# A fused hybrid layer on one core: two gate-weight loads, splits and the LRU recurrence moved to other places of the engines' orders

## The chip, the core and the metric
One core of a Trainium2 chip runs the whole layer in one launch. Its engines (TensorE, VectorE, ScalarE, GpSimd, and SyncE, which only issues DMAs) each run their own instruction list in order and meet only through semaphores: an instruction that waits holds back everything behind it on its engine. The metric is the device time of one execution in microseconds (us), shown as a median.

## The reference
A layer on `x` (2048 tokens, width 1024, float32) with four branches, cut to what matters here:

```python
y_sb   = stick_breaking_attention(q_sb, k_sb, v_sb) * silu(g_sb)
y_pool = multiscale_pool(u_pool, w_pool, pool_scale) * silu(g_pool)
y_lru  = rg_lru(u_lru, ...) * silu(g_lru)
y_xa   = memory_cross_attention(q_xa, mem, w_mem_kv) * silu(g_xa)
merged = sum(sigmoid(merge[n]) * (branch[n] @ w_branch[n]) for n in range(4))
out    = layer_norm(ALPHA * x + merged @ w_out, ln_g, ln_b)

def rg_lru(u, ...):                    # what the change touches
    xc = causal_conv(u, 4 taps) + conv_b
    r, i = sigmoid(xc @ w_rg + b_rg), sigmoid(xc @ w_ig + b_ig)
    log_a = -8 * r * softplus(-lru_L)
    a, b = exp(log_a), sqrt(-expm1(2 * log_a)) * (i * xc)
    h[t] = a[t] * h[t-1] + b[t]        # over all tokens
```

## The kernel before
**Tiling.** The tokens run in two halves of 1024. Everything is kept with channels on the 128 partitions and tokens along the free dimension. Each float32 operand of a projection is split into a high part rounded to the matmul's format (a cast on ScalarE, names ending in H) and a low part (a subtraction, names ending in L), and a product is three matmuls (`pass3`, lines 685 to 687).

**Pairs and pieces.** The input projection is cut into 36 pairs of 128-column weight tiles per half, and one pair is computed by a seven-product scheme (Strassen-like) over 14 pieces of six matmuls, two pieces a product. Every engine has its own `pair(g, hooks)`: for i in 0 to 13 it runs `piece(g, i)`, its own share of the pair, and then what `hooks[i]` holds (on TensorE the hook runs ahead of the piece). The order of the work on each engine is thus written out by hand. The shares:

- SyncE loads the raw weights: RAW[1] of pair g+1 at piece 1 (`load_w`; it waits for `t_lo`, the WL2 of pair g), RAW[0] of g+2 at 12.
- ScalarE: WH2 and the second WHS of its own pair at 0, PSUM copies at 1, 3, 7 and 11 (`shared`, after products 1, 2, 4 and 6; the first to the fourth copy here), WH1 of the next pair at 5, its first WHS at 9, or at 7 in the LRU stage.
- VectorE: WL2 at 1, sums of PSUM into the result at 5, 9, 11 and 13 (`summed`; the first to the fourth sum), and in the LRU stage the first WLS of the next pair at 9 (line 1565); else its WL1 at 6.
- GpSimd: second WLS of its own pair at 1, the four sums of raw weights SR for the next pair at 4, 7, 9 and 11 (the SR of 9 needs product 5), and the first WLS at 9, or in the LRU stage WL1 at 10.
- TensorE waits at piece 0 for WL1; at 2 for the first WLS, the third sum of the pair before and its copies; at 4 for its fourth sum; at 6, 8 and 10 for this pair's first, second and third copy (at 8 also for the second WLS); at 12 for WL2 and the first sum.

**Stages of a half.** Attention (its pairs are interleaved with the attention steps), merge 0, pool (4 pairs), merge 1, LRU (4 pairs, one a head; `LRU0` + h), merge 2, cross attention (4 pairs), merge 3, output projection and norm. A merge has four pairs for the gates, then after its pairs 1, 2 and 3 a part of the product of the branch with its weights (`branch`), for which YH/YL (`split_y`, `rest_y`) and BH/BL (`split_b`, `rest_b`) must be ready.

**The LRU stage.** In pair h, ScalarE computes the first tap of head h (`first_tap`, hook 9), VectorE the other three (`convolve`, 9), ScalarE XCH (`convolved`, 11), VectorE XCL (13). In pair h+1 TensorE puts `gates(h)`, 12 matmuls, ahead of piece 5; ScalarE applies the tanh to them (`gate_values(h)`, 5), then `decays(h)` (11) and `root(h)` behind it; VectorE `variance(h)` (11). The scan itself is VectorE's `recur(h)`, seven instructions (lines 1857 to 1865), in hook 1 of pair h+2. `gate_values(h)` overwrites what `recur(h-1)` reads and waits for it. The gate weights of head h (WGR, split to WGH on ScalarE and WGL on GpSimd) are loaded and split in pair h.

Of the kernel before, what the change touches and what calls it, by code (L numbers as in the profile page):

```python
# [20 lines left out]
HEADS = 4  # L21
# [59 lines left out]
def wait_if(engine, semaphore, count):  # L81
    if count > 0:
        engine.wait_ge(semaphore, count)
# [50 lines left out]
def build(nc, xt, xrow, memt, w8, w4, wgate, wpool, prm, cst, ln_g, ln_b, out):  # L134
    with ExitStack() as ctx:
# [190 lines left out]
        def f_count(half, n, f=FT):  # L326

            return (half * NB + n) * FT + f
# [44 lines left out]
        def _(sp):  # L373
# [124 lines left out]

            def load_gate_weights(half, h):
                hh = half * HEADS + h  # L500
                wait_if(sp, gates_done, 2 * hh)
                wait_if(sp, gw_lo, hh)
                sp.wait_ge(branch_done, f_count(half, 1))
                sp.dma_start(WGR[:].rearrange("p r n -> p (r n)"), wgate[h]).then_inc(gw_in, 16)

            def load_memory_keys(half, h):
# [112 lines left out]
            for half in range(HALVES):  # L619
# [19 lines left out]
                for n, first in enumerate((POOL0, LRU0, XA0)):  # L639
                    for h in range(HEADS):  # L640
                        hooks = {5: lambda: load_gate_weights(half, h)} if n == 1 else {}
                        if n == 2 and h:
                            hooks = {0: lambda: load_memory_keys(half, h), 13: lambda: load_memory_values(half, h)}
                        pair(g0 + first + h, hooks)
                    merge(half, n + 1)
# [343 lines left out]
        def _(act):  # L989
# [274 lines left out]
            def merge(half, n, after={}):  # L1264
# [6 lines left out]
                if n == 2:  # L1271
                    hooks = {3: lambda: (gate(g0, 1), split_y(half, n, (2, 3))),
                             7: lambda: (split_b(half, n, 0), split_b(half, n, 1))}
                else:
                    split_b(half, n, 0)
                    split_b(half, n, 1)
                    hooks = {3: lambda: (gate(g0, 1), split_y(half, n))}
                hooks[11] = lambda: gate(g0 + 1, 0)
# [35 lines left out]


            def split_gate_weights(half, h):
                hh = half * HEADS + h
                act.wait_ge(gw_in, 16 * (hh + 1))
                wait_if(act, gates_done, 2 * hh)
                nc.scalar.copy(WGH[:], WGR[:]).then_inc(gw_hi, 1)  # L1320
# [22 lines left out]
            def gate_values(half, h):  # L1343
                hh = half * HEADS + h
                if h:
                    table(SET_EXP_TANH)
                    act.wait_ge(y_f, y_count(half, 2, h))
                else:
                    for f in (6, 7):
                        wait_kept(act, half, 1, f)  # L1350
# [44 lines left out]
            for half in range(HALVES):  # L1395
# [30 lines left out]
                merge(half, 1, {1: lambda: (pooled(half, HEADS - 1), pool_silu(half, HEADS - 1))})  # L1426

                for h in range(HEADS):
                    hooks = {8: lambda: split_gate_weights(half, h), 9: lambda: first_tap(half, h),
                             11: lambda: convolved(half, h)}  # L1430
                    if h:
                        hooks[5] = lambda: gate_values(half, h - 1)
                        hooks[11] = lambda: (decays(half, h - 1), convolved(half, h), root(half, h - 1))
                    pair(g0 + LRU0 + h, hooks)
# [59 lines left out]
        def _(dve):  # L1494
# [262 lines left out]
            def merge(half, n, after={}):  # L1757
                g0 = half * PAIRS + (M0, M1, M2, M3)[n]
                if n:
                    pair(g0, after)  # L1760
                hooks = {5: lambda: rest_y(half, n)}
                if n == 2:
                    hooks = {1: lambda: recur(half, HEADS - 1), 5: lambda: rest_y(half, n, (2, 3))}
                pair(g0 + 1, hooks)
                for i in range(2, 4):
# [183 lines left out]
            for half in range(HALVES):  # L1949
# [43 lines left out]
                for h in range(HEADS):  # L1993
                    hooks = {9: lambda: convolve(half, h), 13: lambda: convolved(half, h)}
                    if h:
                        hooks[11] = lambda: (silu(half, 2, h - 1, LG[(h - 1) % 2][:]), variance(half, h - 1))
                    if h > 1:
                        hooks[1] = lambda: recur(half, h - 2)
                    pair(g0 + LRU0 + h, hooks)
                merge(half, 2, {1: lambda: recur(half, HEADS - 2),  # L2000
                                11: lambda: (silu(half, 2, HEADS - 1, LG[(HEADS - 1) % 2][:]),
                                             variance(half, HEADS - 1)),
                                13: lambda: rest_y(half, 2, (0, 1))})

# [39 lines left out]
        def _(pool):  # L2044
# [87 lines left out]
            def merge(half, n, after={}):  # L2132
                g0 = half * PAIRS + (M0, M1, M2, M3)[n]
                if n:
                    pair(g0, after)
                if n == 2:
                    pair(g0 + 1, {11: lambda: (rest_b(half, n, 0), rest_b(half, n, 1))})
                else:
                    rest_b(half, n, 0)
                    rest_b(half, n, 1)  # L2140
                    pair(g0 + 1)
                for i in range(2, 4):
# [41 lines left out]
            for half in range(HALVES):  # L2184
# [11 lines left out]
                for h in range(HEADS):  # L2196
                    pair(g0 + LRU0 + h, {11: lambda: split_gate_weights(half, h)})
                merge(half, 2)
# [75 lines left out]
```

## Time and profile before

| | us |
|---|---|
| median of 2 runs (2504.87 to 2505.86) | 2505.36 |
| the profiled execution's own time | 2504.87 |
| its span in the profile | 2503.0 |

The profile lists for each engine its busy time and its instructions in order with start, duration, and, in brackets, how long the engine had been idle before and what released it. Names are the program's tile names; tiles that share memory can show under each other's name (the result tiles GT of a merge mostly show as ST). PE is TensorE, DVE VectorE, ACT ScalarE, POOL GpSimd, SPq the DMA issues of SyncE. The granted clock is TensorE's, as a share of full speed.

### The profile page before, as it was taken

What the parts mean: (1) busy time and instruction counts of PE and PEld (TensorE: products, weight loads), DVE (VectorE), ACT (ScalarE), POOL (GpSimd) and SP (SyncE); (2) the same over time, 40 slices, a digit from 0 to 9 for tenths busy, and PEclk for the clock granted to TensorE, in tenths of its full rate; (3) what the DMA queues carried; (4) which work ended last, traced back from release to release, by engine and by line L of the source; (5) the groups of instructions that cost most, each with busy time, mean ns of one, the idle gap of its engine ahead of it and who ended that gap; (6) DMA issues with size and microseconds to landing.
All of it is one profiled execution on the core that took longest, in us unless ns stands there. A gap on an engine that the chain in (4) does not pass through costs nothing.

```text
span 2503.0 us, 29935 instructions
## 1 busy us (share of the span) xinstructions
PE 2413.2 (96%) x10448; PEld 1926.4 (77%) x10448; DVE 1587.0 (63%) x1994; ACT 1154.8 (46%) x1803; POOL 1214.1 (49%) x759
## 2 busy tenths in 40 slices
PE   8999999999888999999899999999999988999998
PEld 5877778888767888887677777678888767888887
DVE  6677752954675465468887777832864675465566
ACT  4566642342474244322577677742342474244320
POOL 1566643754454344434655555543854454344431
PEclk9999999999999999999999999999999989999999
DMA  5434232134113312372333333222124113312252
GB/s 215 139 123 122 89 101 89 51 101 142 50 45 109 125 56 82 101 277 76 125 98 102 92 120 101 69 87 89 51 93 143 57 45 102 132 55 82 94 194 84
DMA packets 129253, 257.08 MB, mean 103 GB/s; under 512 B 12880, under 2 KB 74320, under 8 KB 128080
## 3 DMA queue, kind: packets, MB, share of 16 engines
q1 hardware_dynamic: 127664, 250.45, 30.5%
q10 hardware_dynamic: 1440, 4.72, 0.6%
q8 instruction: 84, 1.38, 0.2%
q14 instruction: 65, 0.53, 0.1%
HBM read 196.92 MB, written 58.20 MB: 102 GB/s over the span
## 4 chain that ended last, share of the span: by engine, by line
PE 82%; DVE 8%; issue 5%; ACT 3%; POOL 2%; DMA 0%; DVEq 0%; POOLq 0%; ACTq 0%; SPq 0%
PE J L685 17%; PE J L686 16%; PE J L687 16%; PE Z L852 7%; PE OB L822 4%; PE ACC L852 3%; PE OB L852 3%; PE Z L685 1%; PE Z L686 1%; PE Z L687 1%; PE ACC L800 1%; PE ACC L802 1%; PE ACC L810 1%; PE ACC L812 1%; DVE LR L1858 1%
## 5 line engine op out<-in xcount | busy, mean ns | idle before, releaser
L685 PE MATMUL J<-XBH,WHS 128*128 128x512 f32 x1152 | 460.0, 399 | 47.2 <-ACT ST L1076 22.5
L686 PE MATMUL J<-XBL,WHS 128*128 128x512 f32 x1152 | 456.1, 396 | 0.0
L687 PE MATMUL J<-XBH,WLS 128*128 128x512 f32 x1152 | 455.7, 396 | 0.0
L2068 POOL TENSOR_TENSOR WLS<-SR,WHS 128x1024 fp32r<-128x1024 f32 x132 | 354.5, 2685 | 202.7 <-ACT WHS L1008 195.0
L685 PE MATMUL J<-XBH,WH 128*128 128x512 f32 x864 | 348.5, 403 | 12.4 <-DVE XBL L1512 8.7
L686 PE MATMUL J<-XBL,WH 128*128 128x512 f32 x864 | 338.9, 392 | 0.0
L687 PE MATMUL J<-XBH,WL 128*128 128x512 f32 x864 | 338.2, 391 | 0.0
L685 PEld LDWEIGHTS J<-XBH,WHS 128*128 128x128 f32 x1152 | 220.2, 191 | 100.1 <-ACT ST L1076 24.7
L2105 POOL TENSOR_TENSOR PLO<-PF,PHI 128x512 fp32r<-128x512 f32 (+3 forms) x160 | 197.6, 1235 | 136.6 <-DVE PHI L1698 133.2
L687 PEld LDWEIGHTS J<-XBH,WLS 128*128 128x128 f32 x1152 | 220.8, 192 | 47.5
L1545 DVE TENSOR_TENSOR ST<-J,ST 128x512 f32<-128x512 f32 x160 | 109.6, 687 | 232.0 <-PE J L687 176.3
L686 PEld LDWEIGHTS J<-XBL,WHS 128*128 128x128 f32 x1152 | 220.9, 192 | 45.2
L2061 POOL TENSOR_TENSOR SR<-RAW 128x512 f32<-128x512 f32 x71 | 106.6, 1501 | 269.8 <-DMA RAW<-w 241.5
L685 PEld LDWEIGHTS J<-XBH,WH 128*128 128x128 f32 x864 | 164.2, 190 | 53.2 <-DVE XBL L1512 11.7
L2123 POOL TENSOR_TENSOR BL<-BRAW,BH 128x512 fp32r<-128x512 f32 x64 | 85.8, 1347 | 234.4 <-ACT BH L1241 234.4
L1008 ACT CAST WHS<-SR 128x1024 fp32r<-128x1024 f32 x144 | 151.4, 1051 | 90.5 <-POOL SR L2061 83.4
L686 PEld LDWEIGHTS J<-XBL,WH 128*128 128x128 f32 x864 | 164.2, 190 | 36.6 <-issue 4.1
L687 PEld LDWEIGHTS J<-XBH,WL 128*128 128x128 f32 x864 | 163.6, 189 | 35.1
L2061 POOL TENSOR_TENSOR SR<-SR,RAW 128x512 f32<-128x512 f32 x71 | 107.8, 1518 | 109.7 <-PE J L687 105.6
L1076 ACT COPY ST<-J 128x512 f32<-128x512 f32 x160 | 93.0, 583 | 134.3 <-PE J L687 134.2
L1681 DVE SCALAR_TENSOR_TENSOR ARG<-ACC,ARG 128x512 f32<-128x512 f32 (+3 forms) x160 | 97.1, 607 | 89.5 <-PE ACC L802 89.2
L822 PE MATMUL OB<-W,VR 128*128 128x512 f32 (+3 forms) x320 | 141.5, 527 | 0.4 <-DVE Y L1704 0.4
(341 smaller groups left out, 5125.7 us busy)
## 6 DMA issues: line engine op xcount, KB each, us to landing
RAW<-w SPq DMA_DIRECT2D x144, 512.0 KB, 3.7
pk_m<-MB SPq DMA_DIRECT2D x56, 512.0 KB, 5.2
MB<-pk_m SPq DMA_DIRECT2D x48, 512.0 KB, 4.1
KR<-pk_k SPq DMA_DIRECT2D x160, 128.0 KB, 2.1
BRAW<-w SPq DMA_DIRECT2D x64, 256.0 KB, 4.9
VR<-pk_v SPq DMA_DIRECT2D x160, 64.0 KB, 2.0
XRAW<-xt SPq DMA_DIRECT2D x8, 1024.0 KB, 13.1
OR<-w SPq DMA_DIRECT2D x16, 512.0 KB, 7.4
```

Of the source, the lines that this page charges most:

```text
L685: nc.tensor.matmul(to, wh, xh, start=first, stop=True, skip_group_check=True)
L686: nc.tensor.matmul(to, wh, xl, start=False, stop=True, skip_group_check=True)
L687: return nc.tensor.matmul(to, wl, xh, start=False, stop=True, skip_group_check=True)
L822: nc.tensor.matmul(OB[:, a:C], VR[gs % NV][:], W[gs % 2][:, a:C], start=first, stop=end, skip_group_check=True).then_inc(pv_done, 1)
L852: mm = nc.tensor.matmul(BR[p][c][:], w[p][:, k, :], y[k][:, c * C:(c + 1) * C], start=(k == 0 and m == 0), stop=(k == KB - 1 and m == 2))
L1008: nc.scalar.copy(WHS[:, k, :], SR[:, k, :]).then_inc(w_hi, 1)
L1076: nc.scalar.copy(dest(g)[p][:, c * C:(c + 1) * C], J[(g + bank) % 2][:]).then_inc(cp_done, 1)
L1545: V_.tensor_tensor(d, bank[:], d, ALU.add).then_inc(ad_done, 1)
L1681: V_.scalar_tensor_tensor(g, ACC[:, a:C], -1.0, g, ALU.mult, ALU.add).then_inc(arg_done, 1)
L2061: G_.tensor_tensor(SR[:, 4 * j:4 * j + 4], a, b, op).then_inc(s_raw, 1)
L2068: G_.tensor_tensor(WLS[:, k, :], SR[:, k, :], WHS[:, k, :].bitcast(F32), ALU.subtract).then_inc(s_lo, 1)
L2105: G_.tensor_tensor(PLO[gs % 3][:, a:C], PF[gs % 2][:, a:C], PHI[gs % 3][:, a:C].bitcast(F32), ALU.subtract).then_inc(p_lo, 1)
```

## The change
ScalarE instead of SyncE issues the load of WGR: ahead of the LRU pairs for head 0, in hook 7 for the others. ScalarE's WGH stays in hook 8 for head 0 and goes into hook 11, behind `decays`, for heads 1 to 3; GpSimd's WGL goes from hook 11 to hook 8 for all four. VectorE's `recur(h-1)` goes from hook 1 of pair h+1 to hook 13 of pair h, and the last one from merge 2's pair 1 to hook 13 of its pair 0. In `gate_values` the wait for `recur` stands ahead of the table load. In merge 2, GpSimd's first two `rest_b` go from hook 11 of pair 1 to ahead of that pair. In all merges ScalarE's `gate(g0, 1)` goes from hook 3 of pair 1 to hook 1, and `split_y` with it except in merge 2; VectorE's `rest_y` goes from hook 5 to hook 4.

```diff
--- before.py
+++ after.py
@@ -495,13 +495,6 @@
                 for j in (f + 2, f + 3):
                     if n and j < FT:
                         load_merged(half, n, j)
-
-            def load_gate_weights(half, h):
-                hh = half * HEADS + h
-                wait_if(sp, gates_done, 2 * hh)
-                wait_if(sp, gw_lo, hh)
-                sp.wait_ge(branch_done, f_count(half, 1))
-                sp.dma_start(WGR[:].rearrange("p r n -> p (r n)"), wgate[h]).then_inc(gw_in, 16)
 
             def load_memory_keys(half, h):
 
@@ -638,7 +631,7 @@
                 merge(half, 0)
                 for n, first in enumerate((POOL0, LRU0, XA0)):
                     for h in range(HEADS):
-                        hooks = {5: lambda: load_gate_weights(half, h)} if n == 1 else {}
+                        hooks = {}
                         if n == 2 and h:
                             hooks = {0: lambda: load_memory_keys(half, h), 13: lambda: load_memory_values(half, h)}
                         pair(g0 + first + h, hooks)
@@ -1269,12 +1262,12 @@
                     table(SET_EXP_TANH)
                 gate(g0, 0)
                 if n == 2:
-                    hooks = {3: lambda: (gate(g0, 1), split_y(half, n, (2, 3))),
+                    hooks = {1: lambda: gate(g0, 1), 3: lambda: split_y(half, n, (2, 3)),
                              7: lambda: (split_b(half, n, 0), split_b(half, n, 1))}
                 else:
                     split_b(half, n, 0)
                     split_b(half, n, 1)
-                    hooks = {3: lambda: (gate(g0, 1), split_y(half, n))}
+                    hooks = {1: lambda: (gate(g0, 1), split_y(half, n))}
                 hooks[11] = lambda: gate(g0 + 1, 0)
                 pair(g0 + 1, hooks)
                 for i in range(2, 4):
@@ -1313,10 +1306,16 @@
                 silu_of(half, 1, h, half * PAIRS + POOL0 + h, PG[h % 2][:])
 
 
+            def gate_weights(half, h):
+                hh = half * HEADS + h
+                wait_if(act, gates_done, 2 * hh)
+                wait_if(act, gw_lo, hh)
+                act.wait_ge(branch_done, f_count(half, 1))
+                act.dma_start(WGR[:].rearrange("p r n -> p (r n)"), wgate[h]).then_inc(gw_in, 16)
+
             def split_gate_weights(half, h):
                 hh = half * HEADS + h
                 act.wait_ge(gw_in, 16 * (hh + 1))
-                wait_if(act, gates_done, 2 * hh)
                 nc.scalar.copy(WGH[:], WGR[:]).then_inc(gw_hi, 1)
 
             def first_tap(half, h):
@@ -1342,9 +1341,9 @@
 
             def gate_values(half, h):
                 hh = half * HEADS + h
+                act.wait_ge(y_f, y_count(half, 2, h))
                 if h:
                     table(SET_EXP_TANH)
-                    act.wait_ge(y_f, y_count(half, 2, h))
                 else:
                     for f in (6, 7):
                         wait_kept(act, half, 1, f)
@@ -1425,12 +1424,16 @@
                          {3: lambda: load_pool_weights(half), 10: lambda: pool_weights(half)})
                 merge(half, 1, {1: lambda: (pooled(half, HEADS - 1), pool_silu(half, HEADS - 1))})
 
+                gate_weights(half, 0)
                 for h in range(HEADS):
                     hooks = {8: lambda: split_gate_weights(half, h), 9: lambda: first_tap(half, h),
                              11: lambda: convolved(half, h)}
                     if h:
                         hooks[5] = lambda: gate_values(half, h - 1)
-                        hooks[11] = lambda: (decays(half, h - 1), convolved(half, h), root(half, h - 1))
+                        hooks[7] = lambda: gate_weights(half, h)
+                        hooks[11] = lambda: (decays(half, h - 1), split_gate_weights(half, h), convolved(half, h),
+                                             root(half, h - 1))
+                        del hooks[8]
                     pair(g0 + LRU0 + h, hooks)
                 merge(half, 2, {5: lambda: gate_values(half, HEADS - 1), 9: lambda: decays(half, HEADS - 1),
                                 12: lambda: (split_y(half, 2, (0, 1)), root(half, HEADS - 1))})
@@ -1758,10 +1761,7 @@
                 g0 = half * PAIRS + (M0, M1, M2, M3)[n]
                 if n:
                     pair(g0, after)
-                hooks = {5: lambda: rest_y(half, n)}
-                if n == 2:
-                    hooks = {1: lambda: recur(half, HEADS - 1), 5: lambda: rest_y(half, n, (2, 3))}
-                pair(g0 + 1, hooks)
+                pair(g0 + 1, {4: lambda: rest_y(half, n, (2, 3) if n == 2 else range(KB))})
                 for i in range(2, 4):
                     for f in (2 * i - 4, 2 * i - 3):
                         gated(half, n, f)
@@ -1994,13 +1994,11 @@
                     hooks = {9: lambda: convolve(half, h), 13: lambda: convolved(half, h)}
                     if h:
                         hooks[11] = lambda: (silu(half, 2, h - 1, LG[(h - 1) % 2][:]), variance(half, h - 1))
-                    if h > 1:
-                        hooks[1] = lambda: recur(half, h - 2)
+                        hooks[13] = lambda: (convolved(half, h), recur(half, h - 1))
                     pair(g0 + LRU0 + h, hooks)
-                merge(half, 2, {1: lambda: recur(half, HEADS - 2),
-                                11: lambda: (silu(half, 2, HEADS - 1, LG[(HEADS - 1) % 2][:]),
+                merge(half, 2, {11: lambda: (silu(half, 2, HEADS - 1, LG[(HEADS - 1) % 2][:]),
                                              variance(half, HEADS - 1)),
-                                13: lambda: rest_y(half, 2, (0, 1))})
+                                13: lambda: (rest_y(half, 2, (0, 1)), recur(half, HEADS - 1))})
 
                 def hooks_of(h):
 
@@ -2133,12 +2131,9 @@
                 g0 = half * PAIRS + (M0, M1, M2, M3)[n]
                 if n:
                     pair(g0, after)
-                if n == 2:
-                    pair(g0 + 1, {11: lambda: (rest_b(half, n, 0), rest_b(half, n, 1))})
-                else:
-                    rest_b(half, n, 0)
-                    rest_b(half, n, 1)
-                    pair(g0 + 1)
+                rest_b(half, n, 0)
+                rest_b(half, n, 1)
+                pair(g0 + 1)
                 for i in range(2, 4):
                     rest_b(half, n, 2 * i - 2)
                     rest_b(half, n, 2 * i - 1)
@@ -2194,7 +2189,7 @@
                 merge(half, 1, {1: lambda: pooled(half, HEADS - 1)})
 
                 for h in range(HEADS):
-                    pair(g0 + LRU0 + h, {11: lambda: split_gate_weights(half, h)})
+                    pair(g0 + LRU0 + h, {8: lambda: split_gate_weights(half, h)})
                 merge(half, 2)
 
                 for h in range(HEADS):
```

## Rows read from the trace of the kernel before

**Rows 1.** The page, part 1: busy us (share of the span) xinstructions of each engine.
```profile
PE 2413.2 (96%) x10448; PEld 1926.4 (77%) x10448; DVE 1587.0 (63%) x1994; ACT 1154.8 (46%) x1803; POOL 1214.1 (49%) x759
```

**Rows 2.** Stretches: length; PE, PEld, DVE, ACT, POOL busy; clock, DMA share, GB/s.
```profile
621.00:781.00 160.00, 137.72 (x555) 110.92 (x554) 112.26 (x94) 92.96 (x119) 77.69 (x41) 0.91 0.17 54
1937.00:2096.00 159.00, 135.91 (x553) 109.55 (x551) 111.16 (x94) 92.91 (x119) 77.70 (x40) 0.92 0.17 55
781.00:1100.00 319.00, 318.54 (x1454) 260.93 (x1454) 173.78 (x207) 116.46 (x193) 133.40 (x74) 1.00 0.35 117
772.00:776.00 4.00, 3.35 (x8) 2.68 (x9) 2.35 (x3) 2.58 (x5) 1.34 (x1) 0.50 0.27 110
```

**Rows 3.** Timeline of TensorE: start us, us, engine, line, operation, [idle before].
```profile
645.70 0.76 PE L685 MATMUL J<-XBH,WHS 128*128 128x512 f32 x1 [2.65 <-issue]
...
671.89 0.47 PE L685 MATMUL J<-XBH,WHS 128*128 128x512 f32 x1 [2.66 <-issue]
...
717.06 0.76 PE L685 MATMUL J<-XBH,WHS 128*128 128x512 f32 x1 [3.65 <-ACT LU L1076]
...
744.36 0.74 PE L685 MATMUL J<-XBH,WHS 128*128 128x512 f32 x1 [3.61 <-ACT ST L1076]
...
772.64 0.79 PE L685 MATMUL J<-XBH,WHS 128*128 128x512 f32 x1 [7.34 <-ACT ST L1076]
...
780.98 0.62 PE L852 MATMUL Z<-YH,BH 128*128 128x512 f32 x2
...
791.88 0.39 PE L685 MATMUL J<-XBH,WH 128*128 128x512 f32 x1
```

**Rows 4.** Timeline of VectorE; last, line 1565: count, duration ns min/median/max, first and last start.
```profile
671.10 0.68 DVE L1545 TENSOR_TENSOR LG<-J,LG 128x512 f32<-128x512 f32 x1
...
675.71 0.69 DVE L1569 TENSOR_TENSOR WL<-RAW,WH 128x512 fp32r<-128x512 f32 x1
...
686.70 0.68 DVE L1545 TENSOR_TENSOR LU<-J,LU 128x512 f32<-128x512 f32 x1
...
L1565 DVE TENSOR_TENSOR WLS<-SR,WHS x12: 1219/2422/3352, 20.5 to 2034.4; 128x1024 fp32r<-128x1024 f32 x12
```

**Rows 5.** Timelines of ScalarE (716 to 728 us) and GpSimd (661 to 780 us).
```profile
716.87 1.08 ACT L1008 CAST WHS<-SR 128x1024 fp32r<-128x1024 f32 x1
717.82 0.44 ACT L1320 CAST WGH<-WGR 128x256 fp32r<-128x256 f32 x1
...
718.50 1.24 ACT L1334 ACTIVATE XC<-LU,PRM 128x1024 f32<-128x1024 f32 x1
...
722.20 1.06 ACT L1123 ACTIVATE Y<-LG 128x1024 f32<-128x1024 f32 x1
...
726.72 1.03 ACT L1341 CAST XCH<-XC 128x1024 fp32r<-128x1024 f32 x1
727.77 1.28 ACT L991 ACT_TABLE_LOAD   x1
...
661.21 1.29 POOL L2061 TENSOR_TENSOR SR<-RAW,SR 128x512 f32<-128x512 f32 x1 [1.43 <-PE J L687]
...
707.89 1.81 POOL L2061 TENSOR_TENSOR SR<-RAW 128x512 f32<-128x512 f32 x1 [0.43 <-DMA RAW<-w]
...
723.49 1.72 POOL L2166 TENSOR_TENSOR WGL<-WGR,WGH 128x256 fp32r<-128x256 f32 x1
...
758.39 3.08 POOL L2068 TENSOR_TENSOR WLS<-SR,WHS 128x1024 fp32r<-128x1024 f32 x1 [8.00 <-ACT WHS L1008]
...
779.52 2.55 POOL L2123 TENSOR_TENSOR BL<-BRAW,BH 128x512 fp32r<-128x512 f32 x2
```

**Rows 6.** The page, part 6: DMA issues, KB each, median us from issue to landing.
```profile
RAW<-w SPq DMA_DIRECT2D x144, 512.0 KB, 3.7
```

**Rows 7.** Timeline of ScalarE in merge 0 of the first half.
```profile
324.39 0.59 ACT L1076 COPY GT<-J 128x512 f32<-128x512 f32 x1
...
325.83 3.88 ACT L1257 CAST YH<-Y 128x1024 fp32r<-128x1024 f32 x4
```

## Prediction
> **What bounds it now.** I read the busy times first: TensorE works 96% of the span [rows 1], so only its gaps and its clock can be won or lost, unless the change makes new gaps. The waits of TensorE put most of them in the LRU stage, so I looked at stretches [rows 2]. In 621 to 781 us and again in 1937 to 2096 us TensorE is busy for 138 and 136 us at a mean granted clock of 0.91 and 0.92; in the 319 us after the first, 318.5 us at 1.00. Each LRU stage therefore has about 22 us of gaps, and the lower clock behind them costs some 12 more: 48 matmuls take 10.9 us (780.98 to 791.88) [rows 3], 0.227 us each, while after the gap of 7.34 us the 24 up to 780.98 took 8.34 instead of 5.44, 2.9 too many, with the clock granted at 0.50, the lower level of 1.2 GHz, in the first four [rows 2, 3].
>
> The gaps [rows 3] name three causes. At 645.70 and 671.89 piece 2 waits for VectorE's third sum of the pair before, which stands behind the convolution. At 717.06 and 744.36 piece 10 waits for ScalarE's third PSUM copy, which stands behind `gate_values`, which waits for `recur`. At 772.64 the same copy stands behind `split_y` and the last `recur`. These three engines, one waiting for the other in a fixed order, set the pace: a pair takes 27.3 us (717.06 to 744.36) where its 96 matmuls need 21.8.
>
> **Edit 1: GpSimd's weight split at 8 instead of 11, ScalarE's WGH behind `decays`.** In pair 0 WGH is ready at piece 8, and WGL, 1.7 us [rows 5], is only put ahead of the third SR: that SR, VectorE's WLS, the convolution and the third sum come 1.7 us later, and so does TensorE, since it already waits for that sum. In pairs 1 to 3 it is another matter. GpSimd now waits behind piece 8 for a WGH that ScalarE makes in its hook 11, after product 6, the fourth copy and the four activations of `decays`. Behind GpSimd's wait are the third SR and WL1; VectorE's WLS and convolution need that SR, TensorE's next pair needs WL1 at piece 0 and the third sum at piece 2. Before, this SR started as soon as product 5 was made. The queued part is long: from the start of the third SR (661.21) to that of the third sum (671.10) it is 9.9 us [rows 4, 5], plus 0.8 until TensorE starts (671.89) [rows 3].
>
> In this stretch WLS (two SBUF inputs) runs beside GpSimd's WL1. Its 12 executions last from 1.22 to 3.35 us [rows 4], and 9.9 us holds the long form. If VectorE got in first, some 2.1 us less in each of four pairs, 17 us in both halves, would be the bound. The Trainium skill, "SBUF — State Buffer", section "SBUF: two separate sides", says that the port pair is an exclusive lock, taken by whichever of a GpSimd op and a VectorE op with two SBUF inputs starts first. By that rule both lengths are possible and the order of start decides; the long form is what its order "GpSimd first" gives.
>
> **Edit 2: `recur(h-1)` at 13, before the next pair's WL2.** Removed: VectorE's WL2 (0.6 us, 675.71) [rows 4] and its wait for ScalarE's WH2 no longer stand before it, so a `recur` may start 0.6 to 1.3 us sooner, the last one about 2 us. Added: WL2 now comes after `recur`, whose 10.4 us end at 686.70 [rows 4]. WL2 itself is needed by TensorE only at piece 12, but SyncE's reload of RAW[1] waits for it, and then come landing, 3.7 us [rows 6], two SR sums of 1.3 each (the contended 1.8 [rows 5] is the upper bound), and ScalarE's WHS, 1.0. So the next pair's weights, ready before product 5 until now, become late. `table` after instead of before the wait exposes 1.3 us [rows 5] and cancels the earlier `recur` at piece 10.
>
> **Edit 3: WGR's load from SyncE to ScalarE.** The issue costs ScalarE nothing to 0.4 us (no row of this load there; the nearest are the other issues on its queue, which no wait here names); I take 0. A late landing is covered by first tap, copy and `decays`, 6.6 us [rows 5], against 3.7 for a load four times as large [rows 6]. In pair 0 ScalarE waits for the last branch of merge 1 before WH2 and WHS; it still has 2.7 us for 1.6 us of work before its first copy, cost 0. If this cover were gone, the loss would be the landing, 3.7.
>
> **The new cycle** runs through no matmul gap at all: third sum, silu, variance, fourth sum, XCL, `recur`, WL2 15.6 (671.10 to 686.70) [rows 4]; landing 3.7; two SR 2.6; WHS 1.0; first tap 1.6; fourth copy 0.5; `decays` 4.5 (722.20 to 726.72); WGH 0.4 [rows 5]; WGL 1.7; third SR to third sum 9.9. Sum 41.5, and 0.8 for eight handovers of 0.1: 42.3 against 27.3, so 15.0 us more for each of the two pairs that begin with a full cycle. TensorE's own path, with a lower clock behind each new gap, is shorter, so the clock adds nothing here.
>
> Pair 1 has no `recur`, so nothing holds its weights. Its piece 2 starts at 647.4 (1.7 late). 60 matmuls (13.6) and 1.7 of low clock give product 5 at 662.7, product 6 at 665.4; copy, `decays`, WGH, WGL, 9.9 and 0.8 give 683.2, with handovers 683.6, against 671.89. The first two pairs lose 11.7.
>
> **Edit 4: merge 2.** `recur(3)` moves before its pair 1, and GpSimd's `rest_b` 0 and 1 move from behind piece 11 to before the pair, although ScalarE casts those BH only in hook 7. Behind GpSimd's wait is the second WLS, which TensorE needs at piece 8. From the third sum of the pair before: 15.6 + 3.7 + 2.6 + 1.0, `decays` 4.5, copy 0.5, then on VectorE sums, silu, variance and two YL 5.8 (4.6 between 671.10 and 675.71 plus one more 1.2), `recur` 10.4, on ScalarE two YH 1.9 (four took 3.88 [rows 7]), WH1 1.0, copy 0.5, BH 0.6, on GpSimd two BL 2.6 and WLS 2.4 to 3.1 [rows 5], last the 36 matmuls from piece 8, 8.2, with 2.9 of low clock. Sum 64.2, less 0.8 because the third sum is that much before piece 2, plus 1.2 of handovers: 64.6. Before it was 53.9 (780.98 minus 727.1, where piece 2 began: 744.36 less the gap of 3.6 and 60 matmuls). Loss 10.7. The gap at 772.64 vanishes; one of some 13 us at piece 8 takes its place.
>
> **Edit 5: merges 0, 1, 3.** `split_y` and `gate` go ahead of the second copy. In merge 0 of the first half the first copy is late (it ends near 324.5, the second stands at 324.39), and piece 6 waits for it; piece 8 is due 12 matmuls later, at 327.2. The second copy would move to 329.2 [rows 7] and piece 8 to 329.8: 2.5 us of gap and up to 1.7 of clock; I take 3. In the other merges the second copy ends 8.7 us into the pair (product 1 after 2.7, copy 0.5, gate 1.0, four casts 3.9, copy 0.6) and piece 8 is due at 10.9: cost 0, hidden behind matmuls; without that slack it would be the same 3 each.
>
> **Sum.** 11.7 + 15.0 + 15.0 + 10.7 = 52.4 a half, 104.8 for both (the second half has the same gaps [rows 2]), and 3: 107.8. The profiled execution took 2504.87 us, span 2503.0; its time is 0.5 under the median of 2505.36. 2504.9 + 107.8 = 2612.7, say **2613 us**.
>
> **Rivals.** (a) *Not slower*: ScalarE reaches WGH before GpSimd gets to piece 9, as in pair 0, so that the wait is free, and RAW comes in time. Then the table cancels the earlier `recur` and the last gap shrinks by 1.9: 2504.9 − 3.8 = 2501. It decides if `decays` ended before product 5. Against it: the copy before `decays` needs product 6. 0.05; a gain of over 2% needs 50 of the 68 us that gaps and clock cost, for which no edit pays: 0.02. (b) *Only half the cycle*: the wait is free but WL2's lateness is real. The cycle is then 15.6 + 3.7 + 2.6 + 9.9 and 0.4, 32.2, 4.9 over the old one; a half loses 1.7 + 9.8 + 10.7 = 22.2, in all 47.4: 2552. 0.07. (c) *The clock stays low*: TensorE now idles a third of the stage. If it were granted 0.50 throughout, a matmul is 0.43 us, and 72 of them from piece 2 to product 6 are 31 us, with 18.3 to follow: a cycle of 49.3, 7 more. Three such, 7 in merge 2 and 4 at its end make 32 a half: 2677. For it speaks only 772 to 776 [rows 2]; against it, the return to full pace before 780.98. 0.06. (d) My forecast: 0.80.
>
> **Range.** VectorE first at the port gives 2596; contended SR, WLS 3.1 and half of (c) give some 2650. To take in slips in the handovers and leave out no more than 2 in 10: 2575 to 2660. Faster 0.02, same 0.05, slower 0.93; 2% (50 us) is about what a measurement of this kernel can tell from no change.
>
> **What would show it.** Right: GpSimd's third SR waiting for ScalarE's WGH in pairs 1 to 3, then TensorE waiting for WL1 at piece 0 (8 to 10 us), RAW landing some 11 us later than now, WLS of merge 2's pair 1 behind BL, in each half two cycles near 42 us. Wrong: WGH found ready, a pair of 32 us, TensorE waiting only at piece 10, or a granted clock under 0.7 over the stage.

## The result and the profile after

The changed kernel takes 2576.6 us (median of two, 2575.72 to 2577.49) against 2505.36: 71.2 us more, a ratio of 1.028 with a 95% interval of 1.024 to 1.033. The forecast was 2613 us; direction and places are as it has them, the loss is 71 us instead of 108. The stated range was 2575 to 2660: the time lies 1.6 us inside its lower end, and its interval (2566 to 2588 us) reaches out of it.

The page of the changed kernel, part 1, and its two LRU stages as stretches (columns as in [rows 1] and [rows 2]):

```profile
PE 2427.4 (94%) x10448; PEld 1932.0 (75%) x10448; DVE 1575.2 (61%) x1994; ACT 1154.7 (45%) x1803; POOL 1186.5 (46%) x759
```

```profile
622.50:815.50 193.00, 142.85 (x555) 111.98 (x554) 107.40 (x94) 94.81 (x121) 69.48 (x42) 0.87 0.15 48
1976.00:2170.00 194.00, 142.55 (x551) 111.52 (x550) 104.90 (x92) 93.81 (x120) 68.63 (x42) 0.87 0.15 48
```

A stage with 555 matmuls took 160 us and takes 193; its TensorE work grew by only 5 us (a granted clock of 0.87 for 0.91), so 28 of its 33 us are new gaps. The timeline of TensorE in the changed kernel shows whose:

```profile
647.60 0.47 PE L678 MATMUL J<-XBH,WHS 128*128 128x512 f32 x1 [3.01 <-issue]
...
673.98 0.79 PE L678 MATMUL J<-XBH,WH 128*128 128x512 f32 x1 [7.06 <-POOL WL L2048]
...
680.57 0.47 PE L678 MATMUL J<-XBH,WHS 128*128 128x512 f32 x1 [1.10 <-issue]
...
697.30 0.79 PE L678 MATMUL J<-XBH,WHS 128*128 128x512 f32 x1 [2.73 <-ACT LU L1069]
...
712.22 0.79 PE L678 MATMUL J<-XBH,WH 128*128 128x512 f32 x1 [7.75 <-POOL WL L2048]
...
718.80 0.47 PE L678 MATMUL J<-XBH,WHS 128*128 128x512 f32 x1 [1.18 <-issue]
...
750.62 0.79 PE L678 MATMUL J<-XBH,WH 128*128 128x512 f32 x1 [9.36 <-POOL WL L2048]
...
757.21 0.47 PE L678 MATMUL J<-XBH,WHS 128*128 128x512 f32 x1 [1.57 <-issue]
...
805.02 0.80 PE L678 MATMUL J<-XBH,WHS 128*128 128x512 f32 x1 [9.09 <-POOL WLS L2066]
```

Piece 0 now waits for WL1 in LRU pairs 2 and 3 and in merge 2's pair 0, 7 to 9 us, where [rows 3] had no gap. From piece 2 to piece 2 (called the cycle below) a pair takes 38.2 (680.57 to 718.80) and 38.4 us (to 757.21) for 27.3. The wait of 2.7 us for the third copy (697.30) is what is left of the 3.6 at piece 10 before. In merge 2 a wait for WLS of 9.1 us takes the place of the 7.3 for the copy. GpSimd's timeline says why these weights are late:

```profile
697.31 1.28 POOL L2059 TENSOR_TENSOR SR<-RAW 128x512 f32<-128x512 f32 x1 [9.45 <-DMA RAW<-w]
...
707.92 0.72 POOL L2161 TENSOR_TENSOR WGL<-WGR,WGH 128x256 fp32r<-128x256 f32 x1 [7.89 <-ACT WGH L1319]
708.60 1.26 POOL L2059 TENSOR_TENSOR SR<-RAW,SR 128x512 f32<-128x512 f32 x1
...
799.17 3.49 POOL L2121 TENSOR_TENSOR BL<-BRAW,BH 128x512 fp32r<-128x512 f32 x2 [17.27 <-ACT BH L1234]
802.63 2.33 POOL L2066 TENSOR_TENSOR WLS<-SR,WHS 128x1024 fp32r<-128x1024 f32 x1
```

GpSimd stands 7.9 us at WGL with the third SR and WL1 queued behind it (9.5 us in the first such pair), waits 9.5 us for the late reload of RAW[1], and 17.3 us for BH with WLS queued behind.

### The profile page after: what moved, and what is told of

Its sections match the earlier page's. It is cut to its first block, busy times and chain, and to the rows that moved or that the text cites. A ratio compares the mean times of both kernels' runs of the same rounds, so it can differ in the third digit from the quotient of the medians.

```text
span 2573.6 us, 29926 instructions
## 1 busy us (share of the span) xinstructions
PE 2427.4 (94%) x10448; PEld 1932.0 (75%) x10448; DVE 1575.2 (61%) x1994; ACT 1154.7 (45%) x1803; POOL 1186.5 (46%) x759
## 4 chain that ended last, share of the span: by engine, by line
PE 67%; DVE 8%; issue 6%; POOL 3%; ACT 1%; DMA 1%; POOLq 0%; DVEq 0%; SPq 0%; ACTq 0%
PE J L678 13%; PE J L679 13%; PE J L680 13%; PE Z L845 7%; PE ACC L845 3%; PE OB L845 3%; PE OB L815 3%; POOL SR L2059 1%; PE Z L678 1%; PE Z L679 1%; PE Z L680 1%; PE ACC L793 1%; DVE LR L1858 1%; DVE XC L1835 1%; POOL WLS L2066 1%
## 5 line engine op out<-in xcount | busy, mean ns | idle before, releaser
L2066 POOL TENSOR_TENSOR WLS<-SR,WHS 128x1024 fp32r<-128x1024 f32 x132 | 344.3, 2608 | 207.3 <-ACT WHS L1001 199.0
L678 PE MATMUL J<-XBH,WH 128*128 128x512 f32 x864 | 356.0, 412 | 60.0 <-POOL WL L2048 48.3
L679 PE MATMUL J<-XBL,WH 128*128 128x512 f32 x864 | 344.7, 399 | 0.0
L680 PE MATMUL J<-XBH,WL 128*128 128x512 f32 x864 | 344.1, 398 | 0.0
L2059 POOL TENSOR_TENSOR SR<-SR,RAW 128x512 f32<-128x512 f32 x71 | 100.7, 1418 | 93.4 <-PE J L680 88.3
```

The costliest lines, as they stand in the source:

```text
L678: nc.tensor.matmul(to, wh, xh, start=first, stop=True, skip_group_check=True)
L679: nc.tensor.matmul(to, wh, xl, start=False, stop=True, skip_group_check=True)
L680: return nc.tensor.matmul(to, wl, xh, start=False, stop=True, skip_group_check=True)
L2059: G_.tensor_tensor(SR[:, 4 * j:4 * j + 4], a, b, op).then_inc(s_raw, 1)
L2066: G_.tensor_tensor(WLS[:, k, :], SR[:, k, :], WHS[:, k, :].bitcast(F32), ALU.subtract).then_inc(s_lo, 1)
```

## The experiments

Each run was timed (two to ten executions) beside the kernel before on the same chip, whose median was 2501.3, 2504.4 or 2503.8 us in the three groups; ratios and differences go by that. "Edit 1" to "edit 5" are the prediction's.

**Edit 1 alone, and everything but its GpSimd half.** First the kernel before with WGH behind `decays` and WGL in hook 8:

```diff
-                        hooks[11] = lambda: (decays(half, h - 1), convolved(half, h), root(half, h - 1))
+                        hooks[11] = lambda: (decays(half, h - 1), split_gate_weights(half, h), convolved(half, h),
+                                             root(half, h - 1))
+                        del hooks[8]
@@ GpSimd
-                    pair(g0 + LRU0 + h, {11: lambda: split_gate_weights(half, h)})
+                    pair(g0 + LRU0 + h, {8: lambda: split_gate_weights(half, h)})
```

> The kernel before with edit 1 alone: WGL of GpSimd in hook 8, ScalarE's WGH behind decays; recur, RAW[1] and merge 2 as before. Two-link theory: the cycle goes over GpSimd's wait and TensorE's third copy instead of RAW[1]: third sum to the end of recur 13.8, gate values 2.3, copy 0.6, pieces 10 and 11 3.2, copy 0.5, decays 4.5, WGH and WGL 1.1, 9.4, handovers 0.8: about 36 against 27.3, so a half loses 0.4 + 6.8 + 8.8 + 8.8 = 25, in all 50: 2550 to 2560. Rival (needs both edits): near 2505 to 2515.

Measured: 2563.4 us, 62.0 more than before, 1.024 (1.022 to 1.026), a little over the bounds expected. TensorE's timeline in it:

```profile
679.21 0.47 PE L685 MATMUL J<-XBH,WHS 128*128 128x512 f32 x1 [1.11 <-issue]
...
711.97 0.80 PE L685 MATMUL J<-XBH,WH 128*128 128x512 f32 x1 [6.78 <-POOL WL L2052]
718.57 0.47 PE L685 MATMUL J<-XBH,WHS 128*128 128x512 f32 x1 [1.62 <-issue]
...
757.02 0.64 PE L685 MATMUL J<-XBH,WHS 128*128 128x512 f32 x1 [2.04 <-issue]
```

This one edit makes the same wait for WL1 and cycles of 39.4 and 38.5 us. Then the changed kernel with only GpSimd's WGL back in hook 11 (ScalarE's WGH stays late):

```diff
-                    pair(g0 + LRU0 + h, {8: lambda: split_gate_weights(half, h)})
+                    pair(g0 + LRU0 + h, {11: lambda: split_gate_weights(half, h)})
```

> The changed kernel with one edit undone: GpSimd's WGL back in hook 11 (ScalarE's WGH stays behind decays). Two-link theory: the wait of GpSimd ahead of the third SR is gone, only the late RAW[1] is left in the cycle: 13.8 (third sum to the end of WL2) + 3.8 landing + 2.7 two SR + 9.4 (third SR to third sum) = 29.7 to 30 us instead of 38.3, the second transition back to about 26, nothing to be had in merge 2. A half wins 6.8 + 8.3 + 8.3 + some 1, in all 48: 2525 to 2532. Rival (late RAW[1] alone sets the cycle, the GpSimd wait lies beside it): no change, 2577. Rival (TensorE's low clock is what stretches the pairs): a gain of a few us only.

Measured: 2525.2 us, 1.009 (1.007 to 1.011), as expected. The cycle is 30.2 us:

```profile
702.56 0.77 PE L678 MATMUL J<-XBH,WHS 128*128 128x512 f32 x1 [3.95 <-issue]
...
732.72 0.77 PE L678 MATMUL J<-XBH,WHS 128*128 128x512 f32 x1 [3.94 <-issue]
```

One hook number on one engine is thus worth 49 of the 71 us (the ratio falls from 1.028 to 1.009). It isn't the late WGH that costs, but what is queued behind the wait for it.

**Edit 2 alone, and `recur` put back.** The kernel before with `recur` at 13 and the table behind the wait:

```diff
-                    if h > 1:
-                        hooks[1] = lambda: recur(half, h - 2)
+                        hooks[13] = lambda: (convolved(half, h), recur(half, h - 1))
```

and the same for the two `recur` in merge 2.

> The kernel before with edit 2 alone: recur(h-1) in hook 13, its wait ahead of the table load. Two-link theory: late RAW[1] alone makes a cycle of 29.7 to 30, 2.4 more than before, twice a half, and merge 2's last recur is earlier, with TensorE's piece 10 of its pair 1 some 4 us earlier: the two cancel, 2500 to 2512 (same). Rival (RAW[1] sets the cycle of the changed kernel): 38 us cycles, 2550 or more. Rival (recur earlier is a plain gain): 2490.

Measured: 2519.4 us, 18.0 more, 1.007 (1.005 to 1.009): worse than I held likely. The four executions lie between 2514.7, the one traced, and 2523.3. TensorE's timeline has the cycle of 30.2 us, and at the end a new wait of the branch for BL:

```profile
699.82 0.76 PE L685 MATMUL J<-XBH,WHS 128*128 128x512 f32 x1 [3.95 <-issue]
...
730.02 0.76 PE L685 MATMUL J<-XBH,WHS 128*128 128x512 f32 x1 [3.93 <-issue]
...
783.74 1.21 PE L852 MATMUL Z<-YH,BH 128*128 128x512 f32 x2 [2.88 <-POOL BL L2121]
```

GpSimd's first SR waits 9.4 us for RAW there as it does in the changed kernel: the late WL2 by itself makes the pair 2.9 us longer. Then the changed kernel with VectorE's `recur` in its old places. ScalarE's half of edit 2 stays in this run: in `gate_values` the wait is still ahead of the table load.

> The changed kernel with the four recur of each half back in their old places (behind the next pair's WL2). Theory A: where GpSimd waits for WGH, the loop runs over the third SR and the fourth copy, and WL2's place hardly matters; the cycle between two gaps at piece 2 goes from 38.3 to 38 to 39.4 us (as in the kernel before with edit 1 alone) and the time to 2565 to 2580. Theory B (the two lengthen the loop one after the other, as in my sum of 42.3): putting recur back gives at least what adding it alone cost, 18 us, so 2552 to 2559, with a cycle of some 34.

Measured: 2584.8 us, 1.033 (1.031 to 1.035). That is neither theory: if anything a little slower than with `recur` moved. TensorE's timeline, and one row of ScalarE's:

```profile
681.24 0.69 PE L678 MATMUL J<-XBH,WHS 128*128 128x512 f32 x1 [2.06 <-issue]
...
721.08 0.47 PE L678 MATMUL J<-XBH,WHS 128*128 128x512 f32 x1 [1.55 <-issue]
...
760.58 0.47 PE L678 MATMUL J<-XBH,WHS 128*128 128x512 f32 x1 [1.10 <-issue]
```

```profile
704.75 0.59 ACT L1069 COPY LG<-J 128x512 f32<-128x512 f32 x1 [1.99 <-PE J L680]
```

The cycle is 39.8 and 39.5 us. RAW is no longer what is late (GpSimd waits 0.3 us for it); the fourth copy now waits for TensorE's product 6, which waits for the third copy, which waits for `recur` and for the table load of 1.3 us that begins only behind it (at 696.15 us). The kernel without any of edit 2 is the one of edit 1 alone, where the table is loaded during the wait: 39.4 and 38.5 us. With GpSimd's wait in place there are thus two loops of nearly one length, one over WL2 and RAW (38.2 and 38.4) and one over the third copy and TensorE, and edit 2 swaps the second for the first. Alone it costs 18 us; beside edit 1 its two halves together make the two cycles 1.2 us shorter, in sum, than edit 1 alone has them. In time the run with `recur` back is 11 us slower than the changed kernel by the ratio (1.0329 for 1.0284), but the two intervals overlap.

**Edit 3 undone** (WGR loaded by SyncE in hook 5 again, `gate_weights` taken out of ScalarE; all else as changed):

> The changed kernel with WGR's load back on SyncE (edit 3 undone). My prediction had this edit at 0: within 2 us of the changed kernel, a ratio to the kernel before of 1.027 to 1.030, and cycles of 38.2 us as there. Rival: the issue on ScalarE (0.33 us) and what it waits for stand in the loop, and 0.3 to 0.7 us a cycle, 2 to 4 us in all, come back, or the load waits longer on SyncE and some microseconds are lost.

Measured: 2577.7 us, 1.029 (1.028 to 1.031), against 1.028: no difference, and cycles of 38.5 us. Which engine issues this load makes no difference that shows.

**Edit 4's GpSimd half undone** in merge 2:

```diff
-                rest_b(half, n, 0)
-                rest_b(half, n, 1)
-                pair(g0 + 1)
+                if n == 2:
+                    pair(g0 + 1, {11: lambda: (rest_b(half, n, 0), rest_b(half, n, 1))})
+                else:
+                    rest_b(half, n, 0)
+                    rest_b(half, n, 1)
+                    pair(g0 + 1)
```

> The changed kernel with GpSimd's two BL of merge 2 put back behind piece 11. Theory A (my prediction's edit 4): the BL stand ahead of WLS on GpSimd and TensorE waits for WLS at piece 8 (9.1 us in the changed kernel); without them WLS is made as soon as WHS is there, but the branch behind the pair then waits for the BL instead, some 3 us. Comparing the two earlier runs that differ in this, the gaps from 755 us on are 14.1 us with the early BL and 9.7 with the late ones, so 4.4 a half: 2576.6 - 9 = 2568, between 2564 and 2571; merge 2's pair 1 then shows gaps of some 3 us at piece 8 or behind and some 3 at the branch, for the one of 9. Rival B (only recur's new place makes that wait): WLS is as late as before, the time stays at 2575 to 2578 and the gap of 9 us stays.

Measured: 2571.8 us, 1.027 (1.025 to 1.029), some 5 us better than the changed kernel, half of what I expected, and their intervals overlap, so that the time alone doesn't show it. The trace shows where the rest went: the wait of 9.1 us becomes two.

```profile
801.92 0.50 PE L678 MATMUL J<-XBH,WHS 128*128 128x512 f32 x1 [1.77 <-ACT ST L1069]
...
812.68 1.22 PE L845 MATMUL Z<-YH,BH 128*128 128x512 f32 x2 [5.02 <-POOL BL L2121]
```

BL, in either place, waits for a BH that comes late, so its old place isn't good either.

**Edit 5 alone** on the kernel before (`split_y` from 3 to 1 in merges 0, 1, 3, `rest_y` from 5 to 4):

> The kernel before with edit 5 alone: ScalarE's gate and YH casts of merges 0, 1 and 3 ahead of the second copy, VectorE's YL from 5 to 4. Theory A (my prediction): in merge 0 of the first half the second copy comes late and piece 8 waits, a gap of 2.2 us near 330 us as in the changed kernel; the other merges have slack and show no new gap. In all 1 to 3 us over the kernel before. Rival B: the other merges lose as well, in both halves, and it is 10 us or more.

Measured: 2507.8 us, 1.0013 (1.0004 to 1.0022), 3.4 more, just over the bounds expected. One new gap, in merge 0 of the first half, and none in the other merges (the new place of `gate` in merge 2 was not tested by itself):

```profile
331.40 0.47 PE L685 MATMUL J<-XBH,WHS 128*128 128x512 f32 x1 [2.28 <-ACT GT L1076]
```

**More work for GpSimd.** My cycle of 42.3 us was 4 too long, and both terms filled by VectorE's work (15.6 and 9.9) were too long. The suspicion: GpSimd, now idle in its waits, no longer slows VectorE. The changed kernel with two adds more:

```diff
+            def more(half):
+                pool.wait_ge(merged, add_count(half, 1))
+                for _ in range(2):
+                    again[0] += 1
+                    G_.tensor_tensor(ST[2][:], ST[1][:], ST[1][:], ALU.add).then_inc(again_done, 1)
+                    pool.wait_ge(again_done, again[0])
```

called in hook 1 of LRU pairs 2 and 3.

> The changed kernel with two needless adds of 128x1024 on GpSimd behind piece 1 of LRU pairs 2 and 3 (into a buffer whose content is overwritten before it is read). Theory A: my cycle of 42.3 against 38.2 was too long because GpSimd stands idle in its wait while VectorE does recur, so the VectorE steps run in their short form (scan 2.35 instead of 3.08, the two Y products 1.29 instead of 2.39). With GpSimd busy there, these go back to the long form and the cycles that hold them are 1 to 2 us longer; two of them a half, so +3 to +8 us: 2580 to 2585. Rival B (the short form has another reason, such as the clock or the order): the adds lie in GpSimd's wait of 9.5 us for RAW and change nothing, 2575 to 2578.

Measured: 2588.1 us, 1.033 (1.032 to 1.035), some 12 more than the changed kernel. The timelines of TensorE, GpSimd and VectorE in it:

```profile
683.57 0.47 PE L678 MATMUL J<-XBH,WHS 128*128 128x512 f32 x1 [1.10 <-issue]
...
724.53 0.47 PE L678 MATMUL J<-XBH,WHS 128*128 128x512 f32 x1 [1.10 <-issue]
```

```profile
690.83 6.71 POOL L2167 TENSOR_TENSOR ST<-ST 128x1024 f32<-128x1024 f32 x2
703.03 1.28 POOL L2059 TENSOR_TENSOR SR<-RAW 128x512 f32<-128x512 f32 x1 [5.49 <-DMA RAW<-w]
```

```profile
692.17 3.68 DVE L1860 TENSOR_TENSOR_SCAN LT<-LA,SM,LR 128x1024 f32<-128x1024 f32 x1
...
696.07 2.62 DVE L1865 TENSOR_TENSOR Y<-LT,Y 128x512 f32<-128x512 f32 x2
```

The cycle is 41.0 us for 38.3, and the 2.7 are the scan (3.68 for 2.35) and the two products (2.62 for 1.29): 2.7. GpSimd itself had ample time: behind the adds it still waits 5.5 us for RAW. I had expected 1 to 2 a cycle; four cycles of 2.7 are 11.

**The other way: shortening the loop of the kernel before.** [Rows 3] show the third copy late because `gate_values`, waiting for `recur`, stands ahead of it. The kernel before with it behind the copy:

```diff
-                        hooks[5] = lambda: gate_values(half, h - 1)
+                        hooks[7] = lambda: gate_values(half, h - 1)
```

and in merge 2 `gate_values` and `split_y(2, 3)` in hook 7 likewise.

> A version meant to be faster than the kernel before: gate_values in ScalarE's hook 7 instead of 5 and split_y(2,3) of merge 2 in hook 7 instead of 3, both behind the third copy, so that TensorE's piece 10 no longer waits for recur. If ScalarE's order is what makes the gaps at piece 10, those of 2.4 to 7.3 us go; VectorE's own work of some 25 us a pair then sets the pace, and gaps of 2 to 3 us at piece 2 stay: some 3 to 5 us less per half in the LRU pairs and 7 to 9 in merge 2, together 20 to 28 less: 2477 to 2487. If VectorE already sets the pace of the pairs, only merge 2's part is won: 2490.

Measured: 2495.5 us, 0.997 (0.996 to 0.998), 6 us won where I expected 20 to 28. The gaps for the copy are gone, those for the third sum stay, and merge 2's branch waits for BL:

```profile
697.67 0.47 PE L685 MATMUL J<-XBH,WHS 128*128 128x512 f32 x1 [2.65 <-issue]
...
774.25 1.22 PE L852 MATMUL Z<-YH,BH 128*128 128x512 f32 x2 [5.60 <-POOL BL L2123]
```

So next, on top of that, GpSimd's two BL go between the third SR and WLS of that pair (`bl_at` holds them):

```diff
                     sum_raw(g + 1, 2)
+                    for f in bl_at.pop(g, ()):
+                        rest_b(*f)
                     if not quiet(g + 1):
                         rest_of_sums(g + 1, False)
```

> The kernel before with gate_values, and merge 2's split_y, behind the third copy (as in the earlier run of this kind, 6 us under the kernel before), and with GpSimd's two BL of merge 2 between its third SR and its WLS. Theory A: in the earlier run merge 2's branch waited 5.6 us in each half for BL, which stood behind WLS and the fourth SR although BH was ready 6 us before; ahead of WLS the first BL is done before the matmuls of the pair end, the wait falls to under 0.5 us and 10 to 11 us are won: 16 us under the kernel before, a ratio of 0.992 to 0.995. Rival B: WLS or YL is then late and the wait only changes its name: ratio 0.996 to 0.999.

Measured: 2482.6 us, 0.991 (0.990 to 0.993), 21 us under the kernel before, more than expected. The wait is 0.92, and the matmuls behind it run at the higher clock (1.00 granted from 770 to 778 us, where the run above has 0.75 from 774 to 782), 0.72 us for the first two instead of 1.22:

```profile
770.30 0.72 PE L852 MATMUL Z<-YH,BH 128*128 128x512 f32 x2 [0.92 <-POOL BL L2125]
```

And last, with the convolution behind the third sum:

```diff
-                    hooks = {9: lambda: convolve(half, h), 13: lambda: convolved(half, h)}
+                    hooks = {11: lambda: convolve(half, h), 13: lambda: convolved(half, h)}
                     if h:
-                        hooks[11] = lambda: (silu(half, 2, h - 1, LG[(h - 1) % 2][:]), variance(half, h - 1))
+                        hooks[11] = lambda: (convolve(half, h), silu(half, 2, h - 1, LG[(h - 1) % 2][:]),
+                                             variance(half, h - 1))
```

> The kernel above, with VectorE's convolution behind the third sum instead of ahead of it. Theory A: TensorE's gaps of 2.6 to 2.9 us at piece 2 (four a half) are waits for that sum; it comes 4.5 us sooner, the gaps vanish and 20 to 25 us are won beyond the kernel above. Theory B, which I hold likelier: the pairs' pace of 25.1 to 26.3 us is set by the loop from one recur's end (Y) over table, gate activations, first tap, convolution, variance, root to the next recur, which TensorE's gap does not touch and which gets 0.6 us longer by the sum ahead of the convolution; the gap moves to another piece, the pace stays near 26 and the time lies within 6 us of the kernel above.

Measured: 2474.6 us, 0.988 (0.987 to 0.990): 29 us under the kernel before and 8 under the one above, outside the bounds of both theories but nearer to B. The gaps moved to the fourth sum, and the pace stays at 25 to 26 us (696.53 to 722.73 is 26.2):

```profile
696.53 0.50 PE L685 MATMUL J<-XBH,WH 128*128 128x512 f32 x1 [3.18 <-DVE LG L1545]
...
722.73 0.50 PE L685 MATMUL J<-XBH,WH 128*128 128x512 f32 x1 [2.52 <-DVE LG L1545]
```

Of the 3.8 us a half that it won (the branch starts at 766.48 for 770.30), the gap at piece 2 ahead of the first `recur`, 2.6 us as at 645.70 in [rows 3], is the largest part: it lies before the loop begins and is gone. That the `recur` loop sets the rest was argued from the order of the rows and not tested by itself.

## Why the prediction came out as it did

The direction was right, and each wait that it named is in the trace, most of them shorter than it said; the sum was 37 us too large. Nearly every term was too long, the share of edit 2 was attributed wrongly, and that the time is still inside the range, by 1.6 us, is luck: the range had been widened for slips, and none of the terms named for its lower end is what came. The first half went by these shifts, predicted and measured (the second half lost 35.0 us in its stage):

| step | predicted | measured |
|---|---|---|
| edit 5, merge 0 | 3 | 1.4 |
| first two pairs | 11.7 | 7.1 |
| two new cycles | 2 x 15.0 | 2 x 10.8 |
| merge 2 | 10.7 | 4.2 |
| a half | 52.4 and 3 | 34.5 |

Measured are differences of the starts of the same matmuls in the two traces: piece 2 of LRU pair 2 at 671.89 and 680.57, 8.7 later, of which merge 0 had made 1.4 and 0.2 stood before it; piece 2 of merge 2's pair 0 at 726.98 and 757.21; the end of merge 2's pair 1 at 780.98 and 815.46. In the run of edit 1 alone that second matmul starts at 757.02. That is 30.0 us later than before, of which 0.2 stood before the stage, against 30.2 and 1.5 in the changed kernel: edit 1 by itself makes all of the loss in the LRU pairs, 29.9 us for 28.7.

**Edit 1, the queue behind GpSimd's wait**: right, and the largest part, as the two runs on it show. Its terms were long. VectorE's timeline in the changed kernel:

```profile
679.79 0.68 DVE L1548 TENSOR_TENSOR LG<-J,LG 128x512 f32<-128x512 f32 x1
...
685.64 3.31 DVE L1858 SCALAR_TENSOR_TENSOR LR<-LR,XC 128x1024 f32<-128x1024 f32 x1
...
689.17 2.35 DVE L1860 TENSOR_TENSOR_SCAN LT<-LA,SM,LR 128x1024 f32<-128x1024 f32 x1
...
692.95 0.69 DVE L1572 TENSOR_TENSOR WL<-RAW,WH 128x512 fp32r<-128x512 f32 x1
...
709.95 3.29 DVE L1568 TENSOR_TENSOR WLS<-SR,WHS 128x1024 fp32r<-128x1024 f32 x1 [11.91 <-POOL SR L2059]
...
718.02 0.68 DVE L1548 TENSOR_TENSOR LG<-J,LG 128x512 f32<-128x512 f32 x1
...
789.81 1.23 DVE L1858 SCALAR_TENSOR_TENSOR LR<-LR,XC 128x1024 f32<-128x1024 f32 x1
```

and ScalarE's:

```profile
700.07 1.05 ACT L1001 CAST WHS<-SR 128x1024 fp32r<-128x1024 f32 x1 [2.82 <-POOL SR L2059]
...
702.50 0.56 ACT L1069 COPY LG<-J 128x512 f32<-128x512 f32 x1
702.96 1.06 ACT L1116 ACTIVATE Y<-LG 128x1024 f32<-128x1024 f32 x1
...
707.46 0.39 ACT L1319 CAST WGH<-WGR 128x256 fp32r<-128x256 f32 x1
```

Term by term of the cycle of 42.3: third sum to the end of WL2 15.6, measured 13.8 (679.79 to 693.55); landing 3.7, 3.8; two SR 2.6, 2.8; WHS, first tap and copy 3.1, 2.9 (700.07 to 702.96); `decays` 4.5, 4.5; WGH and WGL 2.1, 1.1; third SR to third sum 9.9, 9.4 (708.60 to 718.02). With the hundredths that is 38.2. The 0.8 for handovers was mostly counted twice: the long terms were taken from start to start and hold theirs already. The fourth copy (702.50) follows the first tap without a pause, so TensorE's gap of 2.7 at 697.30 lies beside this loop, as the prediction had it. What failed is the choice of duration: rows of the kernel before, in which GpSimd was busy beside VectorE, for a kernel in which the change itself leaves GpSimd idle there. WLS kept its long form (3.29), as chosen; the short one, with VectorE first, didn't come.

**First two pairs**, 4.6 us too long: pair 0 was to give 1.7 us and gave 0.4 (647.60 for 645.70, 1.5 of it from before), since its WGL took 0.74. The low clock behind the gap at piece 2, 1.7, came to 0.3: piece 2 (647.60) with 72 matmuls, copy, `decays` and WGH at full clock gives 669.3, and WGL starts at 669.7. WGL took 0.72 for 1.7, third SR to third sum 9.4 for 9.9, and the 0.4 of handovers was not there.

**Edit 2**: the wait it named is there (GpSimd stands 9.5 us for RAW, which lands 8.5 us later after the third sum than before, where the prediction has some 11), and alone the edit costs 18 us. But the prediction put the whole lateness of WL2 on top of what edit 1 costs, and the cycles of edit 1 alone are not shorter. Edit 1 brings its own loop of 38.5 to 39.4 us over the third copy and TensorE. I had called TensorE's path the shorter one, without working it out for the case that `recur` had stayed.

**Edit 3** at 0: right. **Edit 4**: the wait for WLS behind BL came at piece 8 as named, 9.1 us for the 13 forecast. `recur` took 6.5 us there (788.56 to 795.04) and not 10.4, with GpSimd idle, and the stretch from third sum to WL2 was 1.8 shorter. The place of BL makes 1.5 of merge 2's 4.2 us: with it put back, merge 2 still loses 2.7. **Edit 5**: right in place and in that the other merges show nothing. The gap of 2.2 us at 330.02 cost 1.4 in the changed kernel, with a granted clock of 1.00 from 326 to 336 us. The gap of 2.3 in the run of edit 5 alone cost 3.6, with 0.83; the forecast of 3 lies between them. **Rivals**: (a) and (b) would have needed WGH to be ready; GpSimd's 7.9 us rule it out. (c) has the clock at 0.50 throughout; it was 0.87 over the stage.

## What to carry to other kernels

An in-order engine's wait is priced by what is queued behind it, not by the work that it guards: WGL is needed late, but its wait stood ahead of weights that TensorE needs at once, and moving it from hook 8 back to hook 11 was worth 49 us. Where engines wait for each other in a ring, work out each loop's length with and without each edit; only the longest counts, and two edits' costs don't add: edits 1 and 2 cost 62 and 18 us alone, and all five together 71. Price an operation from rows in which its neighbours are as busy as they will be after the change.

## What was not expected of the hardware

VectorE and GpSimd slow each other more than I had priced, both ways. L1858 takes 3.31 us beside GpSimd's WLS and 1.23 with GpSimd idle, the scan 3.08 in the kernel before, 3.68 with the added adds and 2.35 with GpSimd idle, the two products 2.39 in the kernel before, 2.62 and 1.29; GpSimd's WGL takes 1.72 beside the convolution [rows 5] and 0.72 with VectorE idle.

The Trainium skill, "SBUF — State Buffer", section "SBUF: two separate sides", calls the shared port pair an exclusive lock for the whole instruction. L1858 agrees within 0.2 us: it starts at 685.64, GpSimd's WLS ends at 687.86, and 2.2 and 1.23 are 3.45 for the 3.31 seen. The scan of 3.68 in the run with more adds does not: waiting out the first add (3.4 from 690.83, so until 694.2) and then 2.35 would give 4.4. Here the measured 3.68 counts; why it is shorter, no run here tells.

The clock behind a gap can't be priced from the gap alone. The changed kernel has the same gap at the same place in both halves: behind 3.01 us (647.60) the clock granted over the next 4 us was 1.00, behind 3.00 us (1997.50) it was 0.59. In two other runs with this gap it was 0.64 (more work for GpSimd) and 0.50 (edit 3 undone). What decides it, no run here tells; a forecast does better with both values as bounds than with one of them as a term.
